# Gated head norm inside the delta stage, router products begun a stage early, and the experts' selection built by one comparison

### What does this kernel compute?

```python
# first block: chunked gated delta rule, two directions, context (256 rows) then x (256 rows), 8 heads of 128
def step(s, inp):
    v_new = u_c - w_c @ s
    s_next = s * gl_c + kd_c.T @ v_new
    o_c = qg_c @ s + qa_c @ v_new
o_f, _ = delta(k, v, ..., sc_f, q)            # the final state of x is not used
o_b, _ = delta(rev(k), rev(v), ..., sc_b, rev(q))
o = o_f + rev(o_b)
y = o * rsqrt(mean(o * o, -1) + EPS) * g_norm * silu(gate)     # per head
x = x + mod * (y @ w_out)                     # then norm and modulation, then the PEER experts

# second block, twice: token mixer, residual, norm, then
grp_logits = t @ w_grp + b_grp                # 4 groups
g_idx = argmax(grp_logits)
exp_logits = t @ w_exp + b_exp                # 8 experts in each group, top 2 of the group
hid = silu(t @ w_gate) * (t @ w_up)
y = y + (hid * combine) @ w_down
```

### What does the change do?

Four things are changed. (1) The last two groups of the delta rule (the last chunk, both halves of the heads) leave out kd, sg, ds and s, the update of a state that nothing reads. (2) The stage dn_gate is gone. Its sums of squares, gain product, roots and gating are in the delta stage: the first half of the heads is summed in the last group, one tile of the second half is squared on ScalarE, and the gating is 16 operations of 128x128 in place of two of 128x2048. The output weights are loaded after TensorE's last step of the delta stage, not after the stage's barrier. (3) In the mixers' out stages the first row tile's router logits follow the last output product; ScalarE rounds the normed rows there (high) and VectorE makes the first tile's remainder (low). (4) In the experts' stage only the second tile's logits and remainder are left. The ranks take 2 products, not 5 with a sum in PSUM; the ten comparisons are one, against a place that is 0 where a row isn't in the group; the split of the first weights (lo 0 A) comes after the selection; VectorE's fills come ahead of the combining weights; and the last fills are awaited after the first half of pass 0 rather than before it.

```diff
+            highs, lows = ([("high", 0)], [("high", 1)]) if split else ([], []), ([("low", 0)] if split else [])
+            dv_s = steps("dve", tr[0::2] + [("x", 0, 0), ("x", 0, 1), ("hn", 0), ("x", 1, 0), ("ev", 0, 0), ("x", 1, 1), ("hn", 1)] +
+                         lows + [("ev", 1, 0)])
+            ac_s = steps("act", tr[1::2] + [("ss", 0, 0), ("half", 0), ("ss", 0, 1), ("rt", 0), ("ss", 1, 0), ("half", 1), ("ev", 0, 1)] +
+                         highs[0] + [("ss", 1, 1), ("rt", 1)] + highs[1] + [("ev", 1, 1)])
...
                 product(1, 1)
+                if logits:
+                    dv_s.wait(e, ("ev", 0, 0))
+                    ac_s.wait(e, ("ev", 0, 1))
+                    logits(e, 0)
...
+                def high(t):
+                    if split:
+                        dv_s.wait(e, ("hn", t))
+                        ac_s.mark(A_.copy(split[0][:, 0, t], HN[:, t]), ("high", t))
...
                 out(0)
+                high(0)
                 second_half(1)
+                high(1)
                 out(1)
...
                 norm(1)
+                if split:
+                    ac_s.wait(e, ("high", 0))
+                    dv_s.mark(V_.tensor_tensor(split[0][:, 1, 0], HN[:, 0], split[1][:, 0, 0], ALU.subtract), ("low", 0))
                 out(1)
...
+        def goes_on(gi):
+            return groups[gi][0] < 3
...
+                            if goes_on(gi - 1):
+                                dl_dv[d].wait(e, (gi - 1, "s"))
+                            else:
+                                dl_ac[d].wait(e, (gi - 1, "vn"))
...
+                    if not goes_on(gi):
+                        continue
                     for h in range(HG):
                         ins = mm(wide(d, "ds")[:, h, :], buf[d]["kd"][:, h, :], buf[d]["vn"][:, h, :])
                     dl_pe[d].mark(ins, (gi, "ds"))
...
+                if gi == NGROUP - 1:
+                    A.activation(sm[:, 144:145], eps_col, ACT.Sqrt)
                 evacuate(gi, "wT", None)
                 evacuate(gi, "vn", None)
+
+            def root(hs, name):
+                ng_ac.mark(A.activation(ng_sum[:, :, hs], ng_sum[:, :, hs], ACT.Sqrt, bias=eps_col, scale=1.0 / P), name)
+            ng_dv.wait(e, "ss0")
+            root(slice(0, HG), "rt0")
+            dl_dv[0].wait(e, (NGROUP - 1, "o"))
+            t = tile(0, NGROUP - 1)
+            for h in range(HG, DN_H):
+                c(A.activation(buf[1]["kd"][:, h - HG, :], O[:, t, h, :], ACT.Square, accum_out=ng_sum[:, t, h:h + 1]))
+            ng_dv.wait(e, "ss1")
+            root(slice(HG, DN_H), "rt1")
+            e.wait_ge(ng_ac.sem, ng_ac.n)
             e.wait_ge(dl_ac[0].sem, dl_ac[0].n)
             return dl_ac[1]
...
+            def recurrence(gi):
+                if goes_on(gi):
+                    update(gi)
                 if with_x(gi):
...
+            gates = gate.rearrange("p t (h d) -> p t h d", h=DN_H)
+
+            def first_sums():
+                for d in range(2):
+                    dl_dv[d].wait(e, (NGROUP - 2, "o"))
+                for t, x in enumerate(("DT", "Araw")):
+                    ins = V.tensor_tensor(buf[1][x], O[:, t, 0:HG, :], O[:, t, 0:HG, :], ALU.mult)
+                c(ins)
+                for t, x in enumerate(("DT", "Araw")):
+                    ins = V.tensor_reduce(ng_sum[:, t, 0:HG], buf[1][x], AX, ALU.add)
+                ng_dv.mark(ins, "ss0")
+                e.wait_ge(s_ng, 16)
+                g4 = gate.rearrange("p t (h d) -> p (t h) d", h=DN_H)
+                c(V.tensor_tensor(g4, g4, bc(ngb, 1, NT * DN_H), ALU.mult))
+
+            def root(hs, name):
+                ng_ac.wait(e, name)
+                c(V.reciprocal(ng_sum[:, :, hs], ng_sum[:, :, hs]))
+
+            def gated(hs):
+                for t in range(NT):
+                    for h in range(hs.start, hs.stop):
+                        ins = V.scalar_tensor_tensor(gates[:, t, h, :], O[:, t, h, :], ng_sum[:, t, h:h + 1], gates[:, t, h, :],
+                                                     ALU.mult, ALU.mult)
+                return ins
...
+                else:
+                    first_sums()
                 recurrence(gi)
+            root(slice(0, HG), "rt0")
+            t = tile(1, NGROUP - 1)
+            dl_dv[1].wait(e, (NGROUP - 1, "o"))
+            c(V.tensor_tensor(buf[1]["DT"], O[:, t, HG:, :], O[:, t, HG:, :], ALU.mult))
+            ng_dv.mark(V.tensor_reduce(ng_sum[:, t, HG:], buf[1]["DT"], AX, ALU.add), "ss1")
+            gated(slice(0, HG))
+            root(slice(HG, DN_H), "rt1")
+            ng_dv.mark(gated(slice(HG, DN_H)), "y")
+            e.wait_ge(ng_dv.sem, ng_dv.n)
...
-        release_ring("dn_delta")
-        osq = arena(10240 + P, 2, DN_H, P)
-        dno_dv = steps("dve", ["ss"] + ["y"])
-        dno_ac = steps("act", ["rt"])
+        def delta_read(sp):
+            for d in range(2):
+                dl_pe[d].wait(sp, dl_pe[d].names[-1])
+        stream.append(delta_read)
         first_wo = ring_loads(io["dn_wo"], 2)
...
-        def dve_dno(e, c):
-            V = nc.vector
-            c(V.tensor_tensor(osq, O, O, ALU.mult))
-            ss = sm[:, 128:144].rearrange("p (t h) -> p t h", t=NT)
-            dno_dv.mark(V.tensor_reduce(ss, osq, AX, ALU.add), "ss")
-
-            e.wait_ge(s_ng, 16)
-            g4 = gate.rearrange("p t (h d) -> p (t h) d", h=DN_H)
-            c(V.tensor_tensor(g4, g4, bc(ngb, 1, NT * DN_H), ALU.mult))
-            dno_ac.wait(e, "rt")
-            c(V.reciprocal(sm[:, 128:144], sm[:, 128:144]))
-            o16 = O.rearrange("p t h d -> p (t h) d")
-            c(V.tensor_tensor(o16, o16, bc(sm[:, 128:144], 2, P), ALU.mult))
-            dno_dv.mark(V.tensor_tensor(g4, o16, g4, ALU.mult), "y")
-            return dno_dv
-
-        def act_dno(e, c):
-            dno_dv.wait(e, "ss")
-            dno_ac.mark(nc.scalar.activation(sm[:, 128:144], sm[:, 128:144], ACT.Sqrt, bias=eps_col, scale=1.0 / P), "rt")
-            return dno_ac
-
-        stage("dn_gate", dve=dve_dno, act=act_dno)
...
+            HNr, HNr32 = r32(RB + 3 * SLOT, 2, NT, D)
+            wrt = ring[:, spare_at:spare_at + KC * 36].rearrange("p (k n) -> p k n", k=KC)
+
+            def router_logits(e, t, s_rt=s_rt, wrt=wrt):
+                e.wait_ge(s_rt, 48)
+                for k in range(KC):
+                    ins = nc.tensor.matmul(PS[:, 0, t * 36:(t + 1) * 36], hT[:, k, t * P:(t + 1) * P], wrt[:, k, :],
+                                           start=(k == 0), stop=(k == KC - 1))
+                return ins
...
+                                    A=arena(23552, D), sq=arena(25600, D), HN=arena(26624, NT, D), split=(HNr, HNr32),
+                                    logits=router_logits)
...
-                    mo_ac.mark(A.copy(HNr[:, 0], HN), "xh")
...
-                    mo_ac.wait(e, "xh")
-                    mo_dv.mark(V.tensor_tensor(HNr[:, 1], HN, HNr32[:, 0], ALU.subtract), "xl")
-                    lo(0, "A")
+                    mo_dv.mark(V.tensor_tensor(HNr[:, 1, 1], HN[:, 1], HNr32[:, 0, 1], ALU.subtract), "xl")
+                    V.tensor_scalar(iota1, iota, 1.0, None, ALU.add)
...
-                    c(V.tensor_copy(rank, PS[:, 1, 0:2 * NGRP].rearrange("p (t g) -> p t g", t=NT)))
-                    c(V.tensor_scalar(cnt, PS[:, 1, 2 * NGRP:3 * NGRP], P + 0.5, float(EPG), ALU.is_ge, ALU.mult))
+                    c(V.tensor_copy(rank4, PS[:, 1, 0:4 * NGRP].rearrange("p (a g) -> p a g", a=4)))
+                    c(V.tensor_tensor(rank4[:, 1::2, :], rank4[:, 1::2, :], bc(rank4[:, 2, :], 1, 2), ALU.add))
+                    c(V.scalar_tensor_tensor(place[:, :, 0:NGRP], rank4[:, 0:2, :], 1.0, v(16, 8), ALU.add, ALU.mult))
+                    c(V.tensor_reduce(mine, place[:, :, 0:NGRP], AX, ALU.add))
+                    c(V.tensor_scalar(place[:, :, NGRP], mine, -float(P), None, ALU.add))
+                    mo_dv.mark(V.tensor_tensor(selr, iota1.unsqueeze(1).unsqueeze(1).broadcast_to([P, NT, NB, P]),
+                                               bc(place, 3, P), ALU.is_equal), "sel")
+                    cnt = rank4[:, 3, :]
+                    c(V.tensor_scalar(cnt, cnt, P + 0.5, float(EPG), ALU.is_ge, ALU.mult))
                     c(V.tensor_tensor(cnt, cnt, iota[:, 0:NGRP], ALU.mult))
                     c(V.tensor_reduce(eo[:, 1:2], cnt, AX, ALU.add))
                     mo_dv.mark(V.tensor_copy(eo[:, 0:1].bitcast(U32), eo[:, 1:2]), "eo")
-                    c(V.tensor_tensor(v(170, 8), rank, v(16, 8), ALU.mult))
-                    c(V.tensor_reduce(mine, v(170, 8), AX, ALU.add))
-                    c(V.tensor_scalar(mine, mine, -float(P), None, ALU.add))
-                    for t in range(NT):
-                        for g in range(NGRP):
-                            V.tensor_scalar(selr[:, t, g, :], iota, rank[:, t, g:g + 1], v(16, 8)[:, t, g:g + 1],
-                                            ALU.is_equal, ALU.mult)
```

(79 more changed lines are left out.)

### Where does the old version spend its time?

One profiled execution on the slowest core, in us unless ns is written; L12 is line 12 of the kernel. 1 busy time (PEld: TensorE's weight loads), 2 busy tenths in 40 slices (PEclk: granted clock), 3 DMA queues, 4 the chain that ended last, 5 costly groups with the idle time before them and its releaser, 6 DMA issues. The chain is left out here.

```text
span 2705.6 us, 46538 instructions
## 1 busy us (share of the span) xinstructions
PE 2507.8 (93%) x18674; PEld 2100.1 (78%) x18674; DVE 1879.8 (69%) x2726; ACT 1346.6 (50%) x1920; POOL 35.3 (1%) x67
## 2 busy tenths in 40 slices
PE   5999999798799999999999798899999698899997
PEld 3885999765469999999999696678888585788885
DVE  3676676638996666666666665488888665688886
ACT  3553443211484444444444453377776453577774
POOL 1000000000000000000000100000000100000000
PEclk8999999989799999999999898799999798899998
DMA  7235000156786665666566740399997621599994
GB/s 290 94 126 187 3 3 2 67 207 220 249 283 198 187 187 186 186 186 187 185 188 186 259 182 13 125 374 363 363 362 285 242 110 66 205 370 364 363 363 169
DMA packets 132278, 553.74 MB, mean 205 GB/s; under 512 B 11351, under 2 KB 13575, under 8 KB 106775
## 3 DMA queue, kind: packets, MB, share of 16 engines
q1 hardware_dynamic: 127966, 536.00, 55.2%
q0 software_dynamic: 4160, 15.56, 1.7%
HBM read 549.36 MB, written 2.16 MB: 204 GB/s over the span
## 5 line engine op out<-in xcount | busy, mean ns | idle before, releaser
L254 PE MATMUL PS<-over,over 128*128 128x512 f32 (+1 forms) x3040 | 1059.3, 348 | 30.7 <-DVE over L742 8.4
L255 PE MATMUL PS<-over,over 128*128 128x512 f32 (+1 forms) x3040 | 1050.5, 346 | 0.0
L256 PE MATMUL PS<-over,over 128*128 128x512 f32 (+1 forms) x3040 | 1049.5, 345 | 0.0
L254 PEld LDWEIGHTS PS<-over,over 128*128 128x128 f32 x3040 | 579.9, 191 | 102.6 <-issue 17.1
L256 PEld LDWEIGHTS PS<-over,over 128*128 128x128 f32 x3040 | 578.8, 190 | 69.9
L255 PEld LDWEIGHTS PS<-over,over 128*128 128x128 f32 x3040 | 579.8, 191 | 66.4 <-issue 0.5
L3054 DVE TENSOR_TENSOR over<-ring,over 128x2048 fp32r<-128x2048 f32 x240 | 548.7, 2291 | 78.9 <-ACT over L2995 78.1
L2995 ACT CAST over<-ring 128x2048 fp32r<-128x2048 f32 x240 | 457.4, 1913 | 38.6 <-PE PS L256 36.0
L1949 DVE TENSOR_TENSOR over<-ring,over 128x1024 fp32r<-128x1024 f32 x256 | 312.9, 1223 | 109.1 <-ACT over L1945 109.1
L1945 ACT CAST over<-ring 128x1024 fp32r<-128x1024 f32 x256 | 267.5, 1046 | 179.2 <-PE PS L256 176.8
L1958 ACT ACTIVATE ring<-PS 128x256 f32<-128x256 f32 x128 | 49.2, 384 | 230.2 <-PE PS L256 230.2
(11 more groups left out here) (467 smaller groups left out, 2438.8 us busy)
## 6 DMA issues: line engine op xcount, KB each, us to landing
ring<-in_w_gate SPq DMA_DIRECT2D x80, 1024.0 KB, 5.1
ring<-in_w_up SPq DMA_DIRECT2D x80, 1024.0 KB, 7.4
ring<-in_w_down SPq DMA_DIRECT2D x80, 1024.0 KB, 8.1
ring<-in_mod_w SPq DMA_DIRECT2D x64, 1024.0 KB, 5.9
ring<-in_peer_u SPq DMA_DIRECT2D x128, 512.0 KB, 3.5
ring<-in_peer_v SPq DMA_DIRECT2D x128, 512.0 KB, 4.1
ring<-in_w_in SPq DMA_DIRECT2D x12, 2048.0 KB, 9.1
ring<-in_dn_w SPq DMA_DIRECT2D x8, 2048.0 KB, 8.3
```

Source lines behind the costliest of these rows:

```text
L254: nc.tensor.matmul(out, lhs[0], rhs[0], start=start, stop=False)
L255: nc.tensor.matmul(out, lhs[0], rhs[1], start=False, stop=False)
L256: return nc.tensor.matmul(out, lhs[1], rhs[0], start=False, stop=stop)
```

### How long did it take before?

| | us |
|---|---|
| median of 3 runs (range) | 2712.32 (2710.44 to 2715.93) |
| the profiled execution | 2707.38 |
| its span in the trace | 2705.6 |
| PE busy | 2507.8 (93%) |
| PEld busy | 2100.1 (78%) |
| DVE busy | 1879.8 (69%) |
| ACT busy | 1346.6 (50%) |
| expert stages' loads (gate, up, down) | 80 each of 1024.0 KB |

### Faster or slower?

Run time went down by 1.2%.

| | before | after |
|---|---|---|
| median (range) of 4 runs each, one chip | 2713.53 us (2710.44 to 2715.93) | 2678.61 us (2677.24 to 2682.91) |
| profiled execution | 2707.38 | 2677.24 |
| its span | 2705.6 | 2675.5 |
| mean granted clock of TensorE | 0.950 | 0.954 |
| PE busy | 2507.8 | 2496.0 |

The medians differ by 34.9 us. The ratio over all runs is 0.9875 (95% interval 0.9858 to 0.9892), which is 33.9 us less (29.3 to 38.5). The spans of the two first traces differ by 30.1 us only.

A forecast was written before the change was run, and what follows sets the result against it. It took TensorE's waits on short VectorE chains as the bound at the changed places. About 10 us at the delta stage's end and 14 in the expert openings sum to 24, less about 1 for slips: 2689 us, range 2682 to 2698.

The forecast's parts named there:

- the delta stage's end: From the group before the last to dn_out's first product: shorter VectorE chains and no state update save some 10 us.
- the two expert openings: Start of each layer's expert stage, barrier to pass 0: near 7 us less in each layer, 14 in both.
- the group before the last: Delta stage: without the state update TensorE drops about 1.8 us of products in this group.
- the wait from the last output to the next stage: Delta stage's end, last output ready to the next stage's first product: falls from 15.2 to about 7 us.
- the products ahead of the last output: Delta stage's last group: without the state update TensorE drops 0.9 us of products there.
- the logits behind the barrier: Each expert stage: of 7.04 us, half moves into a TensorE gap in the stage before, so 3.5 us go.
- the steps from the rank products to the comparison: Each expert stage: with two products and five small operations, 3.85 us becomes 2.2.
- the comparison: Each expert stage, up to the fills: one comparison over 1280 elements takes 1.6 us, where the comparisons took 2.6.
- Awaiting the last fills later: Expert stage: the later wait for the last fills is worth about 0.8 us.
- The strongest way to the other side: Expert stage: late weight splits delay fills and pass 0, TensorE waits on loads, longer gating: 2719 us; slower given 0.02.
- an earlier start should be kept to the end: Experts' passes: TensorE busy for 100 of 100 us at full clock, DMA at 0.92, so earlier starts carry through.
- slips: Whole kernel: about 1 us taken off the 24 us sum of savings.

The follow-up runs named there:

- the delta part alone: Kernel before with only the hunks of the delta stage, the gate stage and the output weights' load: 2696.41 us, ratio 0.9953.
- the experts' part: Kernel before with only the hunks of the out stage and the experts' opening: 2690.69 us, ratio 0.9932.

### Why was the prediction right in direction and too small?

The forecast was 2689 us (2682 to 2698), 23 less than before. Measured were 2678.6, 34.9 less, and in a second session 36.3 less. The direction was right, and the time lies 3.4 us below the range. The places that were forecast gave 26.2 us, which would have put the time near 2687, inside the range. What put it outside is 9 to 10 us in code that the change doesn't touch.

**The main cause** of the gain is three shorter waits of TensorE on VectorE chains and on its own half-clock products: the delta stage's end and the two expert openings. They gave 12.7 + 6.0 + 7.4 = 26.1 us between one pair of traces of the two kernels, and 11.1 + 7.6 + 7.5 = 26.2 between another pair. In two kernels that hold one part of the change each, the delta part alone made the kernel 13.4 us faster and the experts' part 19.2. The other 4.0 us of the first pair (spans 30.1 apart) and 10.5 of the second (36.7 apart) lie outside these three stretches.

**The delta stage's end, forecast at 10 us, is worth 11.1.** The forecast's own terms (8.2 + 1.8 + 0.9) add up to 10.9, so most of this difference is rounding. The forecast had 1.8 us for the group before the last, and the traces have 1.9 (24.5 to 22.6). It let the wait from the last output to the next stage fall from 15.2 to 7 us, and it fell to 6.8, with the 16 gating operations at 0.27 us each. With the unread state update kept, 5.4 us of the 11.1 came back; the other 5.7 are left for the norm and gating in the delta stage and for the stage that is gone. The first trace of before showed 1.5 us more here, because its last group ran at a granted clock of 0.72. A second trace of it, and the kernel with the experts' part alone, whose delta stage is the old one, had 1.00 there and 53.6 us, not 55.1. The forecast of 0.9 us for the products ahead of the last output was right as well: the two outputs were 2.68 us apart in the first trace of before and are 1.72 apart after.

**The openings, forecast at 7 us each, gave 7.6 and 7.5 against the second trace of before.** In the first pair it was 6.0 and 7.4: from the first product behind the first layer's barrier to pass 0 it fell by 7.0 (25.7 to 18.7), but the out stage ahead of that barrier took 1.1 us more. Each term, read from the rows, came out as priced: the logits behind the barrier went from 7.04 to 3.63 us, the steps from the rank products to the comparison from 3.85 to 2.13 (forecast 2.2), and the comparison from 2.59 to 1.55 (forecast 1.6). Awaiting the last fills later is worth 0.8 at the start of pass 0. With the first tile's logits put back, the openings lengthened by 3.1 and 3.4 us and the kernel took 2686.6 us. No run takes out the other terms one by one. The moved logits cost nothing where they went: they ran 1.87 us in a gap of 4.2 us in which TensorE waited for VectorE's norm, and the products on both sides of the gap start 11.2 us apart, before and after.

**The strongest way to the other side did not come.** It was that the weight splits behind the selection would hold back the fills, and the loads' thinner lead would stop the passes. ScalarE's second exponential waited 0.40 us for VectorE, and the fills took 10.06 us against 9.84. Shifted 100 us windows of the passes look alike, with 452 matmuls, TensorE busy throughout at full clock and DMA at 0.92.

**The step that failed is the last: "an earlier start should be kept to the end", less 1 us for slips.** It rested on 100 us of the experts' passes, TensorE busy in all of them at full clock, and took all code outside the changed places as fixed in length. For those passes it held. Elsewhere it didn't: TensorE's granted clock stands at its lower level (1.2 instead of 2.4 GHz) in some stretches, and these don't lie at the same code in every trace. The forecast of 23 us fell 3.2 short of the 26.2 of the changed places (24 forecast there, and 1 taken off for slips); the rest of the miss, 8.7 us in the first session and 10.1 in the second, lies outside. Three kinds are seen. In the windows views the columns are stretch, length, busy times with counts of TensorE, its weight load, VectorE, ScalarE and POOL, granted clock, DMA share and GB/s.

- Stretches that are shorter in every kernel with the change in question. The last pass's down products and the tail took 23.9 to 24.1 us in three traces with the old opening and 22.4 to 22.6 in five with the new one. In the first trace of before the last 12 down products ran at a mean clock of 0.65, and after at 1.00, each time behind the same 2.08 us of idle. Windows view of before, then after:

```profile
2681.30:2686.20 4.90, 4.57 (x12) 3.30 (x12) 0.00 (x0) 0.25 (x1) 0.00 (x0) 0.65 0.00 0
```

```profile
2652.30:2657.20 4.90, 2.98 (x12) 2.17 (x12) 0.69 (x3) 1.01 (x1) 0.00 (x0) 1.00 0.00 0
```

  These 12 products took 4.6 us in all three traces with the old opening, and the 8 products behind them 3.3 to 3.6. In both traces of after it was 3.0 and 3.5 to 3.6, and with the experts' part alone 4.2 and 2.1. So with the new opening the lower clock lay on one of the two groups only, and not always on the same.

- A pair that cancels. dn_out's first 6.0 us ran at a clock of 0.50 in the changed kernel and of 0.70 before (the first two rows), so that 1.2 us of the delta gain of 12.5 were gone when the PEER stage behind it began, and 0.5 of 11.5 in the second pair. That stage then ran its first 7.7 us at a clock of 0.78 to 0.80 instead of 0.60 to 0.64 (the last two rows), and 12.4 were there again in both pairs. It did so in the four traces without the state update and in none of the four with it:

```profile
541.33:547.33 6.00, 6.00 (x22) 4.68 (x23) 1.39 (x2) 1.17 (x2) 0.53 (x1) 0.70 0.93 393
```

```profile
528.82:534.82 6.00, 6.00 (x19) 4.49 (x20) 1.38 (x2) 1.17 (x2) 0.53 (x1) 0.50 1.02 429
```

```profile
580.30:588.00 7.70, 7.70 (x23) 6.33 (x24) 0.00 (x0) 1.39 (x2) 0.53 (x1) 0.64 1.04 407
```

```profile
569.00:576.70 7.70, 7.70 (x28) 6.55 (x29) 0.00 (x0) 1.40 (x2) 0.53 (x1) 0.78 1.04 408
```

  The output norm's gain, used 11.0 us after its issue and not 6.4, was not what TensorE waited for. With the state update kept it was used as late, 11.1 us after, and yet the second of VectorE's four adds stood 17.5 us behind dn_out's first product, as in the first trace of before.

- Stretches that differ between executions of one kernel. The start of the first token mixer took 32.2 us in one trace of before and 35.3 in the other, at a clock of 0.75 and 0.82 for its first 17 us; after took 32.2 in both traces. The code between the two openings took 551.5 us in one trace of after and 548.5 in the other. These two places hold 6.1 of the 10.5 us that the second pair has outside the changed places.

The page "TensorE: Matmul & The Clock Gate" of the Trainium skill (Part 1, "What's actually happening") says that the clock gate's phase differs from run to run, so that one kernel shows different numbers of slow matmuls. The two traces of before agree: 73 matmuls in 10 us in one, 87 in the other.

What stays open is how much of the 9 to 10 us between the medians' gain (34.9 and 36.3) and the 26.2 of the changed places is caused by the shift in time. Seen in every trace are the 1.3 to 1.7 us at the end. Less certain is 1 us in the PEER stages (651.9 to 1583.9 us in the first trace of before): 930.9 to 931.2 in both traces of after and in that of the delta part alone, 931.7 to 932.0 in the four with the update, but 933.5 with the logits put back. The rest differs between executions too, and two traces of each kernel don't tell chance from cause. The 95% intervals of the ratio give gains of at least 29.3 us in the first session and 28.2 in the second, so 2 to 3 us beyond the changed places are clear of noise, and the rest of the 9 to 10 is not. No run held the clock fixed, so that the shift in time causes any of it is argued and not shown.

### What carries over to other kernels?

Price a change at the wait that it shortens, step by step from rows: here the delta stage's end and the openings came within about 1 us of their price. Then remember that on a kernel whose TensorE clock moves between two levels the rest of the program is not a constant. Look for stretches with a granted clock under 1 near the change and after it, take a second trace of the unchanged kernel before trusting a difference of 1 to 3 us in code that wasn't touched, and make the range wider by that on both sides. Work that moves into a gap of a busy engine can be cheaper there than where it stood: the moved logits ran at the full clock and not at half of it.

### What did the runs show of the hardware that was not expected?

- Sixteen logit matmuls of the same form (128x36, f32) took 1.87 us right behind the output products, at a granted clock of 1.00, and 3.63 us behind the barrier, where the granted clock was 0.50 (the windows row below, of the changed kernel).

```profile
1699.10:1707.90 8.80, 4.68 (x21) 4.44 (x21) 5.35 (x18) 5.19 (x4) 0.00 (x0) 0.50 0.83 345
```

- With two 2 MB weight loads issued 7.0 us ahead of it, and not 12.2, a gain load of 512 KB issued at a stage's start was used 11.0 to 11.2 us after its issue in five traces, and 6.3 to 6.4 us in the three with the later weight loads.
- Identical code ahead of any change took 484.6 to 489.4 us to the same instruction over eight traces, a spread of 4.8 us.
